# Gate and path products set one by one between the products of mixer pieces

### What does this kernel compute?

```python
aq, ak, av, gq, gk, gv, gg, lf, lb = split_proj(h @ w['w_in'])
def log_gate(lr, d):
    z = lr.astype(f32) @ w_up[d].astype(f32) + b_up[d].astype(f32)
    return (jax.nn.log_sigmoid(z) / GLA_TAU).reshape(B, L, GLA_HEADS, GLA_DK)
# gla_scan: decays are exponentials of running sums of the logarithms
b = jnp.cumsum(ac, axis=3)
k_in = kc * jnp.exp(b_last - b)
S = ai[..., None] * S + jnp.einsum('bhtd,bhtv->bhdv', ki, vi)
```

### What does the change do?

Three things move; no product is added or left out. The gate products are put one by one behind the product groups of piece 0's second span (seven) and of piece 1's first span (five). The path products go, one tile at a time, behind the product groups of piece 7 (one tile after it); the two small products of the path totals stay behind piece 6. On ScalarE the first logarithms come ahead of the copy of piece 1, and the rounding of the logarithms comes one piece later. On VectorE the low part of piece 3's weights comes ahead of the gates' last step, and VectorE computes the last of the four low parts of the logarithms, which GpSimd did. One of VectorE's score products moves behind the sum of the last piece.

```diff
-            def piece(p, middle=lambda: None):
+            def piece(p, between=lambda c, kk: None):
...
-                        if c == 0:
-                            middle()
+                            if kk < KB - 1:
+                                between(c, kk)
...
+                        if kk < KB - 1:
+                            between(0, kk)
...
+            def gate(n):
+
+                if n == 0:
+                    pe.wait_ge(lr_done, NSP)
+                    pe.wait_ge(gate_in, 16 * 2)
+                    pe.wait_ge(gkv_out, TILES)
...
+            def gates_in_first(c, kk):
+                if c:
+                    gate(kk)
+
+            def gates_in_second(c, kk):
+                if c == 0 and kk < 2 * GATES - KB + 1:
+                    gate(KB - 1 + kk)
+
             def totals():
 
                 pe.wait_ge(c_ready, 3)
-                pe.wait_ge(la_split, Z_FAR)
+                pe.wait_ge(la_split, Z_FAR - 1)
+                pe.wait_ge(la_split_vector, 1)
...
-                for t in range(TILES):
-                    out = banks[:, t // 2, t % 2 * 256:t % 2 * 256 + 256]
-                    pe.matmul(out, path_r[:, t], la_hi[:, t], start=True, stop=False)
-                    pe.matmul(out, path_r[:, t], la_lo[:, t], start=False, stop=False)
-                    if t == 0:
-                        pe.wait_ge(t_split, 1)
-                    pe.matmul(out, sel_r[:, t], t_hi[:], start=False, stop=False)
-                    mm = pe.matmul(out, sel_r[:, t], t_lo[:], start=False, stop=True)
-                    if t % 2:
-                        mm.then_inc(e_ready, 1)
+
+            def path(t):
+                out = banks[:, t // 2, t % 2 * 256:t % 2 * 256 + 256]
+                pe.matmul(out, path_r[:, t], la_hi[:, t], start=True, stop=False)
...
                 if p == 0:
-                    piece(p, gates)
+                    piece(p, gates_in_first)
+                elif p == 1:
+                    piece(p, gates_in_second)
+                elif p == TOTALS + 2:
+                    piece(p, lambda c, kk: path(kk))
+                    path(TILES - 1)
...
# ScalarE
-                    for g in range(GATES - 1):
+                    for g in range(GATES - 2):
                         gate_exp(g)
-                piece_out(p)
-                if p == 0:
+                    piece_out(0)
+                    gate_exp(GATES - 2)
+                    piece_high(PAIRS)
                     gate_exp(GATES - 1)
-                    for g in range(Z_FAR):
-                        gate_ln(g)
...
+                    gate_ln(0)
+                    gate_ln(1)
+                    piece_out(1)
+                    gate_ln(2)
+                    gate_ln(3)
+                elif p == 1:
+                    piece_high(PAIRS + 1)
+                    la_high(0)
+                    la_high(1)
...
# VectorE
-                    fac.score_queries(dve, 0)
                 if p >= SLOTS:
                     piece_sum(p)
+                if p == NP - 1:
+                    fac.score_queries(dve, 0)
                 if p == 0:
                     neg_abs(GATES)
                     pw.low(dve, 2)
+                if p + PAIRS < NP:
+                    pw.low(dve, p + PAIRS)
+                if p == 0:
                     for g in range(Z_FAR):
                         log_sigmoid(g)
-                if p + PAIRS < NP:
-                    pw.low(dve, p + PAIRS)
+                if p == 2:
+                    dve.wait_ge(la_rounded, Z_FAR)
+                    at = slice(2 * (Z_FAR - 1), 2 * Z_FAR)
+                    dve.tensor_tensor(la_lo[:, at], mx.la[:, at], f32(la_hi[:, at]), ALU.subtract).then_inc(la_split_vector, 1)
```

More of the change, by code:

```diff
@@ L806, in first_ffn_and_projections @@
     gate_in, path_in, tail_in = sem("gate_in"), sem("path_in"), sem("tail_in")
-    mask_in = sem("mask_in")
+    mask_in, la_split_vector = sem("mask_in"), sem("la_split_vector")
     gkv_ready, gkv_out = sem("gkv_ready"), sem("gkv_out")
@@ L1133, in owned_keys @@
                 mm.then_inc(p_ready, 1)
[L1135 to L1139, removed]
-                for t in range(TILES):
-                    mm = pe.matmul(banks[:, t // 2, t % 2 * 256:t % 2 * 256 + 256], mx.lr[:, t * P:(t + 1) * P], mx.w_up[:, 0],
-                                   start=True, stop=True)
-                    if t % 2:
[L1144 to L1148, removed]
-                    mm.then_inc(z_ready, 1)
+            def gate(n):
[3 more added lines that the diff above has]
+                    pe.wait_ge(gkv_out, TILES)
+                if n < TILES:
+                    x, w_of = mx.lr[:, n * P:(n + 1) * P], mx.w_up[:, 0]
+                else:
+                    dr, t = divmod(n - TILES, 2)
+                    x, w_of = mx.lr_own[:, t * P:(t + 1) * P], mx.w_up[:, 1 + dr]
+                mm = pe.matmul(gate_bank(n // 2)[:, n % 2 * 256:n % 2 * 256 + 256], x, w_of, start=True, stop=True)
+                if n % 2:
+                    mm.then_inc(z_ready, 1)
+            def gates_in_first(c, kk):
[4 more added lines that the diff above has]
+                    gate(KB - 1 + kk)
             def totals():
                 pe.wait_ge(c_ready, 3)
-                pe.wait_ge(la_split, Z_FAR)
+                pe.wait_ge(la_split, Z_FAR - 1)
+                pe.wait_ge(la_split_vector, 1)
                 for t in range(TILES):
@@ L1158, in totals, with path_totals @@
                 mm.then_inc(t_ready, 1)
-            def paths():
+            def path_totals():
                 pe.wait_ge(t_out, 1)
@@ L1167, in paths @@
                 mm.then_inc(tot_ready, 1)
-                for t in range(TILES):
-                    out = banks[:, t // 2, t % 2 * 256:t % 2 * 256 + 256]
-                    pe.matmul(out, path_r[:, t], la_hi[:, t], start=True, stop=False)
-                    pe.matmul(out, path_r[:, t], la_lo[:, t], start=False, stop=False)
-                    if t == 0:
-                        pe.wait_ge(t_split, 1)
-                    pe.matmul(out, sel_r[:, t], t_hi[:], start=False, stop=False)
-                    mm = pe.matmul(out, sel_r[:, t], t_lo[:], start=False, stop=True)
-                    if t % 2:
-                        mm.then_inc(e_ready, 1)
+            def path(t):
+                out = banks[:, t // 2, t % 2 * 256:t % 2 * 256 + 256]
+                pe.matmul(out, path_r[:, t], la_hi[:, t], start=True, stop=False)
+                pe.matmul(out, path_r[:, t], la_lo[:, t], start=False, stop=False)
+                if t == 0:
+                    pe.wait_ge(t_split, 1)
+                pe.matmul(out, sel_r[:, t], t_hi[:], start=False, stop=False)
+                mm = pe.matmul(out, sel_r[:, t], t_lo[:], start=False, stop=True)
+                if t % 2:
+                    mm.then_inc(e_ready, 1)
             def states(t):
@@ L1203, in _ @@
                 if p == TOTALS + 1:
-                    paths()
+                    path_totals()
                 if p >= 8:
@@ L1408, in _ @@
                 if p == 0:
-                    for g in range(GATES - 1):
+                    for g in range(GATES - 2):
                         gate_exp(g)
-                piece_out(p)
-                if p == 0:
+                    piece_out(0)
+                    gate_exp(GATES - 2)
+                    piece_high(PAIRS)
                     gate_exp(GATES - 1)
-                    for g in range(Z_FAR):
-                        gate_ln(g)
-                if p + PAIRS < NP:
[L1417 to L1420, removed]
+                    gate_ln(0)
[7 more added lines that the diff above has]
+                    la_high(1)
+                else:
+                    piece_out(p)
+                    if p + PAIRS < NP:
+                        piece_high(p + PAIRS)
+                    if p == 2:
+                        la_high(2)
+                        la_high(3)
                 if p == 4:
@@ L1457, in _ @@
                 pool.tensor_copy(dst[:], src[:]).then_inc(c_ready, 1)
-            for g in range(Z_FAR):
+            for g in range(Z_FAR - 1):
                 pool.wait_ge(la_rounded, g + 1)
```

### Where does the old version spend its time?

The page is one execution under the profiler, slowest core; times in us unless marked ns, Lnnn a source line. Parts: engine busy times, 40 slices in busy tenths (PEclk is TensorE's granted clock), DMA queues, the critical chain, the costliest instruction groups (busy, mean ns, idle before and its releaser), DMA issues. The chain is left out here.

```text
span 1192.1 us, 15223 instructions; the slowest of 8 cores (1184.0 to 1192.1 us)
## 1 busy us (share of the span) xinstructions
PE 1148.6 (96%) x6152; PEld 993.1 (83%) x6152; DVE 729.9 (61%) x1261; ACT 389.8 (33%) x616; POOL 120.0 (10%) x85
## 2 busy tenths in 40 slices
PE   7999999999999999999999999989999897999995
PEld 7878888888888888888888888878998686899995
DVE  3876546574737556464647372678456676798962
ACT  4242211212111111121121112754353356687751
POOL 0000101010100101010101000330033321000000
PEclk8899999999999999999999999989988899999998
DMA  9903424242331514142423105020234013767950
GB/s 281 331 31 106 127 66 125 71 142 71 106 106 55 152 42 140 55 124 71 141 71 115 62 1 181 1 73 22 75 104 157 1 55 118 232 212 241 290 177 24
DMA packets 31706, 135.82 MB, mean 114 GB/s; under 512 B 4241, under 2 KB 6463, under 8 KB 25747
## 3 DMA queue, kind: packets, MB, share of 16 engines
q1 hardware_dynamic: 31635, 134.84, 36.6%
HBM read 133.68 MB, written 1.14 MB: 113 GB/s over the span
## 5 line engine op out<-in xcount | busy, mean ns | idle before, releaser
L217 PE MATMUL banks<-h_hi,f_hi 128*128 128x512 f32 x704 | 277.3, 394 | 1.5 <-DVE h_lo L395 1.5
L218 PE MATMUL banks<-h_lo,f_hi 128*128 128x512 f32 x704 | 275.6, 391 | 0.0
L219 PE MATMUL banks<-h_hi,f_lo 128*128 128x512 f32 x704 | 275.5, 391 | 0.0
L217 PEld LDWEIGHTS banks<-h_hi,f_hi 128*128 128x128 f32 x704 | 133.2, 189 | 31.0 <-DVE h_lo L395 2.6
L1579 DVE TENSOR_TENSOR f_act<-banks,f_act 128x512 f32<-128x512 f32 x44 | 30.4, 691 | 206.1 <-ACT f_act L1261 206.1
L219 PEld LDWEIGHTS banks<-h_hi,f_lo 128*128 128x128 f32 x704 | 133.2, 189 | 27.9
L218 PEld LDWEIGHTS banks<-h_lo,f_hi 128*128 128x128 f32 x704 | 133.4, 189 | 27.3
L217 PE MATMUL banks<-f_hid_hi,f_hi 128*128 128x512 f32 x352 | 138.6, 394 | 4.3 <-DVE acc L1598 4.3
L1598 DVE TENSOR_TENSOR acc<-banks,acc 128x512 f32<-128x512 f32 x160 | 108.4, 688 | 54.8 <-PE banks L219 54.7
L219 PE MATMUL banks<-f_hid_hi,f_lo 128*128 128x512 f32 x352 | 138.1, 392 | 0.0
L218 PE MATMUL banks<-f_hid_lo,f_hi 128*128 128x512 f32 x352 | 137.9, 392 | 0.0
(11 more groups left out here) (293 smaller groups left out, 1772.7 us busy)
## 6 DMA issues: line engine op xcount, KB each, us to landing
f_raw<-ffn SPq DMA_DIRECT2D x66, 512.0 KB, 4.9
ada<-w_ada SPq DMA_DIRECT2D x28, 1024.0 KB, 6.3
last_raw<-ffn SPq DMA_DIRECT2D x44, 512.0 KB, 5.0
last_raw<-ffn_down SPq DMA_DIRECT2D x16, 704.0 KB, 6.8
ada_first<-w_ada SPq DMA_DIRECT2D x8, 1024.0 KB, 24.7
pw_raw<-w_pw SPq DMA_DIRECT2D x12, 512.0 KB, 5.0
acc<-x SPq DMA_DIRECT2D x4, 1024.0 KB, 20.0
x<-x SPq DMA_DIRECT2D x4, 1024.0 KB, 13.5
```

Source lines behind the costliest of these rows:

```text
L217: pe.matmul(out, w_hi, x_hi, start=first, stop=False, **kw)
L218: pe.matmul(out, w_hi, x_lo, start=False, stop=False, **kw)
L219: return pe.matmul(out, w_lo, x_hi, start=False, stop=last, **kw)
```

### How fast was the old version?

| what | before |
|---|---|
| median of 3 runs (range) | 1193.77 us (1193.53 to 1216.0) |
| profiled execution: time, span | 1193.94 us, 1192.1 us (core 7) |
| spans of the 8 cores | 1184.0 to 1192.1 us |
| mean granted TensorE clock of the cores | 0.970 to 0.977 |
| busy: PE, DVE, ACT, POOL | 96%, 61%, 33%, 10% |

### What was predicted before the run?

The changing stretch was taken as bound by TensorE, partly at its lower clock. Gates 4.7 us plus paths 4.3 us made 9.0 us, of which 7 us was booked: 1186.5 us, range 1181 to 1193.

### Faster or slower?

Change in run time: +0.32%.

The changed kernel takes 1196.8 us (median of 21 runs, 1193.83 to 1219.5) against 1193.25 us for the kernel before (21 runs): a ratio of 1.0032, 95% interval 1.0023 to 1.0040, so about 3.8 us slower. Runs in which the cores of one die ran at a lower clock throughout are left out of all ratios here; they sit in some of the medians. The profiled execution took 1196.94 us.

A forecast was written before the change was run, and what follows sets the result against it.

The forecast's parts named there:

- The spread gates would give back 4.7 us: Pieces 0 and 1: last four gates and piece 0's second span, 9.4 us at 0.50, give back half; likely, 7 in 10.
- if that keeps the clock up: Condition for both stretches: one gate or path tile behind each dense product group keeps TensorE from its lower clock.
- The spread paths would give back 4.3 us: Piece 7 and paths: four tiles at 0.59 us less give 2.4 us, piece 7 gives 1.9 us; held as even.
- The new order on ScalarE and VectorE: Earlier logarithms and the low part on VectorE only keep later pieces from waiting; booked at nothing.
- The strongest way to the other side: Mixed stretches also fall to half clock, pieces 0, 1 and 7 drawn out: some 3 us lost, 1197 us; no separate chance.

### Why was the prediction wrong?

It forecast 1186.5 us, 7 us faster, from two stretches that would be spared the half clock: pieces 0 and 1 with their twelve gate products, and piece 7 with the path products. The first went the other way.

- **The spread gates would give back 4.7 us: wrong, and the main cause of the outcome.** With a gate set behind each dense group, pieces 0 and 1 took 29.2 us instead of 21.6 (medians of the eight cores). With the gates alone spread the kernel was 9.5 us slower than before (ratio 1.008, 1.0049 to 1.0111). The step that failed is "if that keeps the clock up", held as likely: on all eight cores the clock fell to 0.50 among the mixed products, and on the slowest it stayed there for about 20 us, against 9.4 us on the slowest core with the gates in a row.
- **What the sum left out: the turns.** It priced the mixed products as dense products plus gates. In a row a gate takes 0.45 us and a dense group of three products takes 0.34 us; set side by side they take 1.13 us, so each of twelve gates adds 0.34 us, 4.1 us in all at full clock. With dense products at 0.12 us (256 columns) and 0.11 us (192), two pieces and twelve gates in a row come to 48 x 0.12 + 48 x 0.11 + 12 x 0.45 = 16.4 us at full clock. Before, then, 21.6 - 16.4 = 5.2 us went to the low clock; after, 29.2 - 16.4 - 4.1 = 8.7 us. So of the 7.6 us, 4.1 are turns and 3.5 are more half clock. By the same sum, a clock that held would have given 16.4 + 4.1 = 20.5 us and so only 1.1 of the 4.7 us. Two runs bear out the price of the turns: with the gates in six stops of two, the sum is 16.4 + 6 x 0.34 = 18.5 us, and seven cores that kept their clock took 18.6 us; the eighth, with the same instructions and the clock fallen, took 28.0. With one gate behind every second group, it is 20.5 us again, and TensorE went through pieces 0 and 1 in 20.9 us on a core that kept its clock (864.6 to 885.5), before it waited for VectorE.
- **The spread paths would give back 4.3 us: right, a little low.** From the first path to the first state product the cores took 11.0 us instead of 15.9, all at 1.00. The sum took four tiles of paths at the low clock where the slowest core had five (906.16 to 913.32 us). The paths alone spread made the kernel 3.2 us faster (ratio 0.9973, 0.9959 to 0.9987); there the clock fell on two of the eight cores, on which the stretch took 18.6 and 18.0 us, and the slowest core sets the time. The prediction had its odds turned about: it held the gates as likely and the paths as even.
- **The new order on ScalarE and VectorE was booked at nothing: no effect is seen in the time.** Without the spread products it gave a ratio of 0.9994 (0.9981 to 1.0008). But it did not keep the later pieces from waiting, as the prediction had it: from piece 2 to the first path the cores took 15.0 us instead of 14.2, with TensorE idle for 1.46 us instead of some 0.7.
- **The strongest way to the other side** that the prediction named had 1197 us from gates and paths both drawn out at half clock. The measured 1196.8 us agrees by luck: the gates alone lost more than that, and the paths, which kept their clock, paid part of it back.

The Trainium skill, in "TensorE: Matmul & The Clock Gate", section "HAM oscillation — how this bites in real kernels", lays the fall of the clock to gaps in which TensorE stands idle. Here the measurement differs and decides: TensorE is booked busy 4.00 of 4.00 us in each stretch around the fall, on the slowest core from 872 to 896 us. The next section of that page, "A second HAM failure mode: psum-queue depth-cycling", tells of a kernel that cycles through PSUM banks and has very short idle times between groups of products, with which the clock swings. Whether the 0.34 us at each gate are such idle times no run here shows; the trace books none of them as idle.

What stays open is which property of the mix the clock answers to. The path tiles had the same period as the gates, 1.13 us, and kept it on all eight cores (on six with the paths alone spread). With the gate operands rounded, so that a gate is one instruction instead of two, six cores of eight lost it; with six stops of two gates, or one gate behind every second dense group, seven kept it through the mixed products. Nor does a row of gates lose it each time at once: before the change one core kept it until the gates were done and took 18.3 us for the stretch.

### What carries over to other kernels?

Small products between dense ones are not always free filler: price the pair from a trace in which they alternate, not each from its own row, and set them in as few stops as the consumers allow. Here twelve single gates lengthened their stretch by 7.6 us, where six pairs shortened it by 3.0 (21.6 to 18.6) on seven cores of eight. Look behind the stretch too: 2.6 of these 3.0 us were lost again on the way to the paths (16.8 us instead of 14.2), most of it in waits, so that even the pairs gained hardly anything over the row. Not every mix costs turns: a path tile and a dense pair took 1.13 us spread, and 0.86 and 0.27 us apart. And test two spreads one at a time: by itself, the spread of the paths gained 3.2 us and that of the gates lost 9.5.

### What did the runs show of the hardware?

A product of 34 rows between products of 128 rows starts 0.20 us after the last of them instead of 0.11, and the second dense product behind it is again 0.20 us after the first, or nearly, whether the gate has one pass or two. A gate of two passes also takes 0.62 us from its start to the next dense product (870.34 to 870.96) instead of 0.45 in a row. These three make up the 0.34 us but for rounding. The weight loads of the changed kernel (core 3) show part of what happens there:

```profile
870.04 0.19 PEld L219 LDWEIGHTS banks<-h_hi,pw_lo 128*128 128x128 f32 x1
...
870.96 0.19 PEld L217 LDWEIGHTS banks<-h_hi,pw_hi 128*128 128x128 f32 x1 [0.33 <-issue]
```

Among dense products a load starts some 0.1 us ahead of its product (870.04 and 870.14). Behind the gate it starts only with its product (both at 870.96), after 0.33 us in which nothing was loaded.

The weight load of a gate is no shorter: 187 ns against 188 ns for 128 rows (medians in the kernel before). The Trainium skill, in "TensorE: Matmul & The Clock Gate", section "LDWEIGHTS (loading the stationary operand)", has it that the columns set the time of a load and not the rows; this trace agrees.

TensorE's clock fell without any booked idle time, and the same instructions kept it on one core and lost it on another (18.6 and 28.0 us with six stops of two gates). A prediction of such a stretch is one of odds over eight cores, of which the slowest sets the time.
